# A longer weight ring, moved modulation products and reordered stage borders in a two-layer conv and attention step

**Trace summary.** How to read it: one execution, slowest core, us unless ns; L and a number is a source line. 1 busy time by engine, 2 the same in 40 slices (tenths; PEclk the granted TensorE clock), 3 DMA queues, 4 the chain that set the end, 5 groups by cost and what they waited for, 6 DMA issues and landing times.

```text
span 2941.7 us, 37610 instructions; the slowest of 8 cores (2917.3 to 2941.7 us)
## 1 busy us (share of the span) xinstructions
PE 2475.1 (84%) x12939; PEld 1110.0 (38%) x12939; DVE 1599.2 (54%) x1755; ACT 1363.7 (46%) x1868; POOL 1212.0 (41%) x1231
## 2 busy tenths in 40 slices
PE   4787987878998797898568777798878999999998
PEld 1333433434443343343223323333334444444445
DVE  2365765846276446553462565636728645763851
ACT  3142424435256433434465566678744534543432
POOL 1154544644276536443144133231134535644634
PEclk9898999989999998999788899999989999999999
DMA  8637453354346544443214200011014444644661
GB/s 163 129 62 177 82 92 69 57 95 83 68 79 143 129 72 85 87 80 72 40 27 89 72 8 11 8 26 58 16 32 80 79 83 97 157 78 79 118 115 58
DMA packets 68282, 231.93 MB, mean 79 GB/s; under 512 B 7552, under 2 KB 13184, under 8 KB 65024
## 3 DMA queue, kind: packets, MB, share of 16 engines
q0 software_dynamic: 47216, 170.55, 34.7%
q1 hardware_dynamic: 20880, 58.97, 5.9%
HBM read 370.65 MB, written 29.36 MB: 136 GB/s over the span
## 4 chain that ended last, share of the span: by engine, by line
PE 57%; DVE 17%; issue 8%; DMA 8%; ACT 7%; POOL 4%; DVEq 0%; SPq 0%; ACTq 0%; POOLq 0%
PE ps L563 26%; PE ps L649 17%; PE ps L823 4%; DVE ra L1425 4%; PE ps L836 3%; DMA wr<-wup 3%; PE ps L743 3%; DVE ev L1425 2%; DMA h<-x_in 2%; DMA ra<-modw 2%; ACT wr L1264 1%; DVE yb L1526 1%; DVE tm L1507 1%; DVE u L1510 1%; POOL rs L1877 1%
## 5 line engine op out<-in xcount | busy, mean ns | idle before, releaser
L563 PE MATMUL ps<-u,wr 128*128 128x512 bf16 x5328 | 1222.0, 390 | 116.0 <-DMA wr<-wup 88.9
L563 PEld LDWEIGHTS ps<-u,wr 128*128 128x128 bf16 x5328 | 526.5, 100 | 772.7 <-issue 197.9
L1425 DVE SCALAR_TENSOR_TENSOR ev<-ps,par,ev 128x1023 f32<-128x1023 f32 (+1 forms) x336 | 429.0, 1281 | 281.0 <-ACT ev L1050 156.6
L649 PE MATMUL ps<-ra,wr 128*128 128x512 bf16 (+1 forms) x2338 | 516.6, 384 | 26.2 <-DVE ra L1490 10.1
L1425 DVE SCALAR_TENSOR_TENSOR ra<-ps,par,ra 128x1023 f32<-128x1023 f32 (+1 forms) x192 | 245.4, 1280 | 260.9 <-ACT ra L1050 210.9
L649 PEld LDWEIGHTS ps<-ra,wr 128*128 128x128 bf16 x2338 | 230.9, 99 | 307.9 <-issue 48.2
L1264 ACT ACTIVATE wr<-ps 128x1024 bf16<-128x1024 f32 x320 | 309.4, 1021 | 74.1 <-PE ps L823 71.2
L1050 ACT ACTIVATE ev<-ps,par 128x1024 f32<-128x1024 f32 x168 | 185.8, 1110 | 282.9 <-PE ps L563 282.5
L1839 POOL TENSOR_TENSOR rs<-rs,sqb 128x512 f32<-128x512 f32 (+1 forms) x149 | 173.0, 1161 | 284.3 <-ACT sqb L1098 279.9
L1826 POOL TENSOR_TENSOR ra<-ev 128x1023 bf16<-128x1023 f32 (+1 forms) x84 | 197.5, 2351 | 117.9 <-DVE ev L1425 95.2
L836 PE MATMUL ps<-wr,ra 128*128 128x512 bf16 x640 | 197.6, 387 | 15.6 <-DVE yb L1651 10.0
(11 more groups left out here) (223 smaller groups left out, 2835.6 us busy)
## 6 DMA issues: line engine op xcount, KB each, us to landing
wr<-wup POOLq DMA_DIRECT2D x132, 512.0 KB, 6.2
wr<-wdn POOLq DMA_DIRECT2D x41, 704.0 KB, 6.4
wr<-win POOLq DMA_DIRECT2D x24, 768.0 KB, 8.9
h<-x_in SPq DMA_DIRECT2D x12, 1024.0 KB, 14.7
ra<-modw POOLq DMA_DIRECT2D x24, 512.0 KB, 12.1
h_mem<-h SPq DMA_DIRECT2D x24, 512.0 KB, 5.3
wr<-modw POOLq DMA_DIRECT2D x24, 512.0 KB, 7.3
h<-h_mem SPq DMA_DIRECT2D x12, 1024.0 KB, 13.7
```

The lines of the kernel that those rows point to most:

```text
L563: ins = mm(k.bank(b + ct), weight(kc), u[:, kc, ct * 512:ct * 512 + 512], start=(kc == 0), stop=(kc == KC - 1))
L649: ins = mm(k.bank(b, n), w3[:, c, :], right(c), start=(c == 0), stop=(c == nk - 1))
L1425: ve.scalar_tensor_tensor(out=out, in0=src, scalar=w, in1=out, op0=ALU.mult, op1=ALU.add).then_inc(*mine.mark("tap" if j else "tap0", *point))
```

**Timings so far.**

- time, median of 3 runs (lowest to highest): 2944.66 us (2941.88 to 2951.27)
- the profiled execution's own time: 2942.71 us
- its span on the slowest core (all cores): 2941.7 us (2917.3 to 2941.7)
- TensorE busy: 2475.1 us, 84% of the span, 12939 matmuls
- VectorE, ScalarE, GpSimd busy: 1599.2, 1363.7, 1212.0 us (54, 46, 41%)
- mean granted TensorE clock, slowest core: 0.935
- chain that ended last, by engine: TensorE 57%, VectorE 17%, issue 8%, DMA 8%, ScalarE 7%, GpSimd 4%
- weight loads: up-projection blocks: 132 of 512 KB, 6.2 us from issue to landing (median)

**Computes.**

```python
for i in range(DEPTH):                                  # 2 layers, D_MODEL 1024, D_FF 2816
    s1, sc1, g1, s2, sc2, g2 = split(silu(c) @ mod_w[i] + mod_b[i], 6)
    u = rms_norm(h, norm_mix_pre[i]) * (1 + sc1) + s1
    if i % 2 == 0:                                      # y = W_out(B * conv3(C * (W_in x)))
        b, cg, xp = split(u @ w_in, 3)
        y = (b * dwconv3(cg * xp, conv_k)) @ w_out
    else:                                               # rms-normed q, k; rotary on latents
        y = block_attention(q, k, v) @ attn_w_o
    h = h + g1 * rms_norm(y, norm_mix_post[i])
    u = rms_norm(h, norm_ffn_pre[i]) * (1 + sc2) + s2
    g, up = split(dwconv3(u @ w_up[i], ffn_conv[i]), 2)
    h = h + g2 * rms_norm((silu(g) * up) @ w_down[i], norm_ffn_post[i])
```

**Patch.** The weight ring becomes one space of 12288 columns in which blocks of their own sizes (2048 to 3072) lie end to end; a block is loaded once the blocks that it overlaps have been used. The modulation products of the conv layer move to other points of the stage and to other PSUM banks. In the output stages the first two products are those of the half whose inner tile has no border column (`out_order`, `first_blocks`), and the second half's norm sum runs within the output stage. In attention the two broadcast products of a job stand two steps apart, the late heads of S1 take two steps each, and some squares and sums move between ScalarE, VectorE and GpSimd.

```diff
-    n0 = len(ring)
-    while len(ring) % 4 != 2:
-        ring.append(None)
-    n1 = len(ring)
+    attention = len(ring)
     ring += ffn_blocks(1, S0, [(1, 5, b) for b in range(4)])
     ring += ffn_blocks(1, S1, [])
     ring += [("wup", 1, PU, c) for c in range(NCF)] + [("wdn", 1, PU, 7)]
-    return ring, n0, n1
+    return ring, attention
...
+RING, RING_A = weight_ring()
 ARING = attention_ring()
+
+
+def ring_places():
+
+    begin, before, o = [], [], 0
+    for i, name in enumerate(RING):
+        n = BLOCK[name[0]]
+        if i == RING_A:
+            o = 4096
+        elif o + n > 24 * 512:
+            o = 0
+        first = RING_A if i >= RING_A else 0
+        before.append(max([j for j in range(first, i) if begin[j] < o + n and o < begin[j] + BLOCK[RING[j][0]]], default=None))
+        begin.append(o)
+        o += n
+    return begin, before
+
+
+RING_AT, RING_BEFORE = ring_places()
+ARING_BEFORE = [max(j for j in range(RING_A) if RING_AT[j] < 1024 * (i + 1) and 1024 * i < RING_AT[j] + BLOCK[RING[j][0]]) for i in range(4)]
...
-    return tag[:2] == "wo" or tag == "f00" and m % 2 == 1
+    return tag in ("wo2", "wo1") and m % 2 == 0 or tag == "f00" and m % 2 == 1
...
-    return (k.gp if norm == "f10" else k.act)("ssq", norm, ct, kc)
+    return (k.gp if norm in ("a0", "f10") else k.act)("ssq", norm, ct, kc)
...
+def mod_bank(l, part):
+    return {(0, 0): 7, (0, 2): 5, (0, 3): 7, (0, 4): 7, (0, 5): 5}.get((l, part), 6)
...
+def out_order(tag):
+
+    cts = out_stage(tag)[4]
+    order = [(m, ct) for m in range(KC) for ct in cts]
+    return order if tag[:2] == "wo" else [order[i] for i in (0, 2, 1, 3)] + order[4:]
...
+    def first_blocks(w3, nk, right, tag, pair):
+
+        l, U = out_stage(tag)[:2]
         name = ("c", U) if tag[0] == "c" else ("f%d" % l, U)
-        done = vec if tag[0] == "c" else gp
-        return [done("a3", *name, nk - 3), done("a3", *name, nk - 1), vec("edge", *name) if U != PU else None]
+        inner = vec if tag[0] == "c" else gp
+        pe.wait_ge(*inner("a3", *name, nk - 3))
+        for b, n, m, ct in pair:
+            free(b)
+            for c in range(nk - 2):
+                mm(k.bank(b, n), w3(m)[:, c, :], right(c, ct), start=(c == 0), stop=False)
+        pe.wait_ge(*inner("a3", *name, nk - 1))
+        for b, n, m, ct in pair:
+            block(b, n, w3(m), nk, lambda c: right(c, ct), tag, m, ct, act("sq", tag, m, ct), nk - 2)
+            yield
+
+    def out_weights(tag, m):
+        l, U, _, nk, cts = out_stage(tag)
+        if tag[:2] == "cv":
+            name = ("wout", U, m // 2)
+            w3 = wslot(k, name)[:, (m % 2) * 1024:(m % 2) * 1024 + 1024]
+            pe.wait_ge(*k.w_in(*name))
+        elif tag[:2] == "wo":
+            name = ("wo", U, m)
+            pe.wait_ge(*k.aw_in(*name))
+            return name, aslot(k, name)
+        else:
+            name = ("wdn", l, U, m)
+            w3 = wslot(k, name)
+            pe.wait_ge(*k.w_in(*name))
+        return name, w3.rearrange("p (k n) -> p k n", n=128)
 
     def out(tag):
         l, U, _, nk, cts = out_stage(tag)
-        bi = 0
-        for m in range(KC):
-            if tag[:2] == "cv":
-                name = ("wout", U, m // 2)
-                w3 = wslot(k, name)[:, (m % 2) * 1024:(m % 2) * 1024 + 1024].rearrange("p (k n) -> p k n", n=128)
-                pe.wait_ge(*k.w_in(*name))
-            elif tag[:2] == "wo":
-                name = ("wo", U, m)
-                w3 = aslot(k, name)
-                pe.wait_ge(*k.aw_in(*name))
-            else:
-                name = ("wdn", l, U, m)
-                w3 = wslot(k, name)[:, 0:2816].rearrange("p (k n) -> p k n", n=128)
-                pe.wait_ge(*k.w_in(*name))
-            for ct in cts:
-                if tag[:2] == "wo":
-                    split = None
-                    pe.wait_ge(*(vec("po", 3, 6) if U == PU else vec("on", 15 if U else 7, 1)))
-                    q = {PU: k.UQ, S0: k.UU, S1: k.UE}[U]
-                    right = lambda c: q[:, c, ct * 512:ct * 512 + 512]
-                else:
-                    split = inner(tag) if m < 2 else None
-                    right = lambda c: k.a3(c, ct * 512, ct * 512 + 512)
-                b = BANKS[tag][bi % len(BANKS[tag])]
-                bi += 1
-                block(b, 512, w3, nk, right, tag, m, ct, split, act("sq", tag, m, ct))
-                if ct == cts[1]:
-                    prod.same("used", *name)
+        q = {PU: k.UQ, S0: k.UU, S1: k.UE}[U] if tag[:2] == "wo" else None
+        right = lambda c, ct: k.a3(c, ct * 512, ct * 512 + 512) if q is None else q[:, c, ct * 512:ct * 512 + 512]
+        order = out_order(tag)
+        bank = lambda i: BANKS[tag][i % len(BANKS[tag])]
+        done = 0
+        if q is not None:
+            pe.wait_ge(*(vec("po", 3, 6) if U == PU else vec("on", 15 if U else 7, 1)))
+        else:
+            done = 2
+            w3 = [out_weights(tag, m)[1] for m in range(2)]
+            for _ in first_blocks(lambda m: w3[m], nk, right, tag, [(bank(i), 512) + order[i] for i in range(2)]):
                 yield
+            if U != PU:
+                pe.wait_ge(*vec("edge", *(("c", U) if tag[0] == "c" else ("f%d" % l, U))))
+        for i in range(done, 16):
+            m, ct = order[i]
+            name, w3 = out_weights(tag, m)
+            block(bank(i), 512, w3, nk, lambda c: right(c, ct), tag, m, ct, act("sq", tag, m, ct))
+            if ct == cts[1]:
+                prod.same("used", *name)
+            yield
...
-        for n in range(320 + 11):
+            free(7)
+            for g in range(2):
+                ins = mm(k.bank(7, 256, g * 256), k.selsb[:, (2 * a + g) * 128:(2 * a + g + 1) * 128], hl, start=True, stop=True)
+            ins.then_inc(*prod.mark("bc", J, a))
+            emptied[7] = vec("on", J, a)
+
+        for n in range(320 + 13):
             if n < 320:
                 scores(n)
-            if 0 <= n - 2 < 320:
-                values(n - 2)
+            v = n - 2
+            if 20 < v < 320 and v % 20 == 1:
+                values(v - 1)
+            if 0 <= v < 320 and (v % 20 or v == 0):
+                values(v)
             for part, at in ((0, 9), (1, 19)):
                 J, c = divmod(n - 5, 20)
                 if 0 <= J < 16 and c == at:
                     denominators(J, part)
-            J, c = divmod(n - 10, 20)
-            if 0 <= J < 16 and c == 19:
-                spread(J)
+            for a in range(2):
+                J, c = divmod(n - 10 - 2 * a, 20)
+                if 0 <= J < 16 and c == 19:
+                    spread(J, a)
             yield
...
-    weave(conv_in(S0, 0), (conv_mods(2), 2, 0.5), (stats("c1", 6), 13, 0.28))
-    run(out("cv0"))
-    weave(conv_in(S1, 1), (tail("cv0"), 1, 1), (conv_mods(3), 7, 0.5), (stats("c2", 6), 12, 0.18))
-    run(out("cv1"))
-    weave(conv_in(PU, 2), (tail("cv1"), 1, 1), (conv_mods(4), 8, 1), (conv_mods(5), 15, 1), (stats("f01", 6), 19, 0.5))
+    g = stats("c1", 6)
+    weave(conv_in(S0, 0), (take(g, 1), 17, 1))
+    weave(out("cv0"), (g, 1, 1), (conv_mods(2), 4, 0.34))
+    g = stats("c2", 6)
+    weave(conv_in(S1, 1), (tail("cv0"), 1, 1), *early_late(conv_mods(3), 3, (3, 0.34), (17, 1)), (take(g, 1), 19, 1))
+    weave(out("cv1"), (g, 1, 1))
+    g = stats("f01", 6)
+    weave(conv_in(PU, 2), (tail("cv1"), 1, 1), *early_late(conv_mods(4), 3, (5, 0.34), (19, 1)), (take(g, 1), 19, 1))
     halo_norm("f0")
-    run(out("cv2"))
-    weave(ffn_in(0, S1, 1), (tail("cv2"), 1, 1), *early_late(stats("f02", 6), 1, (34, 1), (43, 1)))
-    run(out("f01"))
+    weave(out("cv2"), (g, 1, 1), (conv_mods(5), 4, 0.34))
+    g = stats("f02", 6)
+    weave(ffn_in(0, S1, 1), (tail("cv2"), 1, 1), (take(g, 1), 34, 1))
+    weave(out("f01"), (g, 1, 1))
...
-    weave(take(g, 148), (heads(S1, k.UQ, 4, 20, [7], 7, None, True), 1, 1 / 8.2))
+    weave(take(g, 144), (late_heads(S1, k.UQ, 4, 20, 7), 1, 0.227))
...
-    def weights(name, ahead=3):
-
-        last = min(RING.index(name) + ahead, len(RING) - 1 if RING_B <= RING.index(name) else RING_A - 1)
-        while issued["ring"] <= last:
+    def weights(name, most=99):
+
+        here = RING.index(name)
+        end = RING_A if here < RING_A else len(RING)
+        while issued["ring"] < end and most > 0 and (RING_BEFORE[issued["ring"]] is None or RING_BEFORE[issued["ring"]] < here):
             i = issued["ring"]
             issued["ring"] += 1
-            if i in (RING_B, RING_B + 1):
+            most -= 1
+            if RING_BEFORE[i] is not None:
+                gp.wait_ge(*prod("used", *RING[RING_BEFORE[i]]))
+            elif i >= RING_A and RING_AT[i] >= 4096:
                 gp.wait_ge(*prod("pv", 319))
                 gp.wait_ge(*vec("sum", 15, 9))
-            elif i in (RING_B + 2, RING_B + 3):
+            elif i >= RING_A:
                 gp.wait_ge(*prod("used", "wo", S1, 7))
-            elif i > 3:
```

(163 more changed lines are left out.)

253 lines of the change are left out of this document (127 added, 126 removed).

**Effect.** Change in run time: -9.1%.

The changed kernel took 2689.26 us (median of 3 runs, 2664.84 to 2898.68) against 2944.66 us: 0.909 of the time before (95% interval 0.898 to 0.919), about 270 us less. The forecast was 2845 us.

The account below looks back on a forecast made before the run. The prediction took TensorE to bound the kernel; its terms (65, 35, 20, 20 and 10 us) summed to 150 us, of which two thirds, 100 us, were kept, giving 2845 us, range 2795 to 2895.

Parts of the forecast that it names:

- TensorE bounds the kernel: Whole kernel: TensorE has matmuls in flight in most slices, so the time to win is what it spends waiting.
- The deeper ring: Feed-forward up-projection blocks: loads go out two blocks earlier, taking 65 us off 88.9 us of waits.
- The modulation products: Conv stages: products move later, to where their weights should have landed, taking 35 us off 45.1 us of waits.
- Attention: Spread products wait 13.3 and 13.1 us; two steps between them remove about 20 us with the neighbouring waits.
- The border: The border wait of 10.1 us goes with its neighbours: 10 us off.
- The norm sums moved into the output stages: Second half's norm product, waiting 30.4 us for GpSimd's sum of squares, moves into the following down-projection: 20 us off.
- A third is given back: Whole sum: the next engine lies behind each wait, so two thirds of 150 us are kept, 100 us.
- nothing is added for the clock: Whole kernel: no gain counted for a clock that may rise when the gaps close.
- The way to end slower: GpSimd falls behind issuing weight loads under moved sums and squares: about 2970 us; chance of slower 0.06.

**Why the prediction was wrong.**

The main cause of the measured 9.1% is that TensorE stopped waiting, most of all for weights: the longer ring put alone into the old kernel took 2838.6 us, 3.6% (about 106 us) less, and cut TensorE's waits for up-projection blocks on one core from 83.1 to 4.8 us. The attention steps are second: put back alone into the changed kernel they cost 77 us, while the two attention stretches of the trace had lost 57. Then come the modulation products, 44 us, and the norm placed among the context heads, 23 us by the best runs and 19 by the trace. These prices were taken in different kernels, so their sum need not be the gain. Over the whole run TensorE's idle time fell by 209 us and, with the same 12939 matmuls, its busy time by 69 us, while its granted clock rose from 0.935 to 0.971.

What failed is the size and not the direction: the forecast counted 150 us of waits, gave a third of them back, added nothing for the clock, and had too little for the ring and for attention and nothing for the context heads. Point by point:

- *TensorE bounds the kernel and its waits are the time to win.* Right.
- *The deeper ring is worth 65 us, since loads go out only three blocks ahead and some of those blocks, of modulation weights, give TensorE little work.* The mechanism was right: GpSimd issued a load at 613.08 us when TensorE had 1.1 us left of its chunk, a modulation block gave it 0.54 us more, and the load took 6.4 us; 66.8 of the 88.9 us of waits lie in the four stages with such blocks. The size was off. All but 5 us of the wait went, where I had left a quarter of it, and the matmuls behind the waits came faster: in the S1 up-projection stage the clock rose from 0.93 to 1.00, which was 11 of the 28 us that the stage lost. I also took the row for 15 waits of some 6 us, when one of them is 20.0 us, at the start of layer 1, where two blocks were issued ahead and now are four.
- *The modulation products are worth 35 us.* Right in kind and nearly in size: at their old places they wait 40.4 us again and the kernel takes 44 us longer.
- *Attention is worth 20 us.* This is the term that was sized worst. I priced only two rows of waits, 13.3 and 13.1 us, because they named the spread products. The first attention stretch alone had 77 us of idle TensorE (333.6 - 256.3) in 13 rows. One is mostly a single wait of 15.7 us at its start, which the attention steps do not touch; the others are up to 13.1 us each, too small to stand out: head sums, value products, spreads. With the steps put back the stretch was 337.8 us, with them spread out 279.1; of the difference 38.7 us was idle time and 20.0 us slower matmuls. I should have read the idle time of the stretch and asked how much of it the steps share.
- *The context heads* had no term at all, though the stretch had the lowest clock: 0.84 from 1351.6 to 1598.4 us, with TensorE busy 173 of 247 us. They gave 37 us, 19 of them by the norm's new place; 15 more lie in one wait for VectorE that fell from 31.2 to 16.0 us.
- *The border is worth 10 us.* Right in kind: the four feed-forward output stages of the latent halves, which have the border, shrank by 2.7 to 5.2 us each, 14 us in all; the two of the context, which have none, by 7.8 and 2.7. One of the four, before the change and after it (from to, length, TensorE busy first):

```profile
720.89:800.36 79.47, 77.98 (x359) 34.86 (x356) 23.91 (x37) 21.18 (x36) 22.00 (x23) 0.98 0.44 75
```

```profile
620.36:696.71 76.35, 76.35 (x360) 34.60 (x357) 26.26 (x38) 21.08 (x37) 25.44 (x28) 1.00 0.48 85
```

  TensorE now has a matmul in flight for all 76.35 us, at a clock of 1.00. No run isolates this part.
- *The norm sums moved into the output stages are worth 20 us.* The wait fell by 15.2 us (30.4 to 15.2). It wasn't isolated either, and part of it is the ring's: with the ring alone the same wait fell on one core from 29.2 to 20.3 us.
- *A third is given back, since the next engine lies behind each wait, and nothing is added for the clock.* Both halves of this step failed. With the ring alone, on one core, idle time fell by 68 us for 78 us of waits removed: about 10 us came back, an eighth. To this came 28 us of shorter matmul time, so that the core won 96 us, more than the waits. Over the whole change the time with matmuls in flight fell by 69 us, a quarter of the gain; it goes with the clock, which I had seen dip in the stretches with low TensorE share and then left out.
- *The way to end slower: GpSimd falls behind in issuing loads.* The danger is real. The change also puts ScalarE's silu of a chunk behind the first eviction of the next, which I passed over. With loads only three blocks ahead GpSimd then waits 98 us for that silu in one stage, TensorE 136.3 us for up-projection blocks in all, and the kernel takes 2850.5 us; with the silu back at its old place, still three ahead, 2752.4 us. The deep ring hides this lag: in the changed kernel GpSimd still waits 40.7 us for the silu in that stage, but TensorE in the whole run only 4.7 us for up-projection blocks and 11.0 for down-projection blocks. Undoing the depth in the changed kernel therefore shows 186 us, which overstates it; the honest prices are 106 us (alone on the old kernel) and 88 us (with the silu as before). The two agree if the 20.0 us wait at the start of layer 1 is taken from the first, since the second keeps the four blocks there. Whether the later silu gains anything beside the deep ring was not tried.

On the clock: the 32 matmuls behind a 4.76 us wait took 8.63 us, the first eight of them at a granted clock of 0.50; those ahead of it took 7.07 at 1.00. The Trainium skill, page "TensorE: Matmul & The Clock Gate", section "HAM oscillation — how this bites in real kernels", describes this: waits for data between groups of matmuls throttle the clock, and each group then begins slow. The traces here agree, for six more waits of 3.5 to 7.5 us for up-projection blocks: the 32 matmuls behind each took 8.4 to 9.9 us, at a granted clock of 0.71 to 0.84. Behind one of 0.54 us they took 7.07, at 1.00.

What stays open: some 50 us of the 277 that the prices above leave (106, 57, 44 and 19 taken off), which no run covers (borders, norm sums, silu, residual split, the rest of the context heads), how the gain of attention divides among its three steps, and how much of the 69 us the clock alone explains.

**What to carry to other kernels.**

Price a change to the order of work by the idle time of the whole stretch that it touches, not by the rows of waits that bear the name of what moves: many rows of a few us, and the slower matmuls behind them, are where attention hid most of its gain. Look at the longest wait of a row as well as at its total: one wait of 20.0 us among fifteen had another cause. When gaps of several us on TensorE close, expect clock to come back; here the shorter matmul time was a third of what the waits themselves gave. Where one engine both computes and issues the loads, the depth of prefetch has to cover that engine's lag, as it did here. And a part put back into the new kernel can cost more than it won (186 against 106 us for the ring, 69 against 57 for the attention stretches), so try it both in the new kernel and alone in the old one before putting a price on it.

**What the runs showed of the hardware.**

The cost of a wait on TensorE did not end with the wait. In the S1 up-projection stage the same matmuls (1199 and 1196 recorded) were in flight for 178.75 us at a granted clock of 0.93 in the kernel before, with 16.4 us of waits for weights, and for 167.94 us at 1.00 with the ring alone, with 1.9 us of them. Over the whole run of a kernel that was already 84% busy the time with matmuls in flight fell by 69 us, 2.3% of its time, while the clock rose from 0.935 to 0.971.
